# One-column softmax statistics taken for two attention steps at once, and ScalarE's transposed-step copies placed one step later

### What is the reference?

```python
# A
sc = where(mask, q @ k.T * scale, NEG); p = softmax(sc)
a = p[:, :, 0] - lam * p[:, :, 1]; o = a @ v
# B, C, X
p = softmax(q @ k.T * scale + bias_or_mask); o = p @ v
# N
o_c = masked_softmax(q @ k_c.T * scale, cmp_mask) @ v_c
o_s = masked_softmax(q @ k_g.T * scale, key_pos <= t) @ v_g
s_w = q @ k_b.T * scale                    # the window reaches back into zero padding
o_w = masked_softmax(s_w, mask_w) @ v_b
out = g[..., 0:1] * o_c + g[..., 1:2] * o_s + g[..., 2:3] * o_w
```

### Which lines change?

Three things are altered. DVE now works in pairs of steps: it scores both, and only then normalises both steps of the pair before. The one-column operations of a pair (reciprocal, the addition of the padding term in `w`, and the two extra operations of the last `w` tile) become one instruction over two neighbouring columns; normalising waits for the exponential of the second step of its pair. ACT's one-column exponential of the `w` steps is likewise taken once for two columns, and waits for the scores of both. Third, ACT's copy of a transposed step comes one step later in its queue: beside the exponential of step k it copies step k-`lag`, where it was step k-`lag`+1.

```diff
         def act_attention(act, names, o_to):
-            for slot in range(len(seq) + lag - 1):
+            for slot in range(len(seq) + lag):
...
-                        if e.m == "w":
+                        if e.m == "w" and slot % 2 == 0:
+                            act.wait_ge(s_masked, e.s + 2)
                             at = (52 if e.qt == TT - 1 else 8) + e.c
-                            act.activation(st[:, 48 + e.c:49 + e.c], st[:, at:at + 1], ACT.Exp)
+                            act.activation(st[:, 48 + e.c:50 + e.c], st[:, at:at + 2], ACT.Exp)
...
-                t = slot - (lag - 1)
+                t = slot - lag
                 if t >= 0 and seq[t].turned:
...
         def dve_attention(dve, order, names, mask_of, gate_of=None):
-            for slot in range(len(seq) + 1):
-                if slot <= last:
-                    e = seq[slot]
...
-                if slot:
-                    e = seq[slot - 1]
-                    dve.wait_ge(s_exp, e.s + 1)
...
-                        if e.m == "w":
-                            order(dve.scalar_tensor_tensor(st[:, 12 + c:13 + c], st[:, 48 + c:49 + c], C("pads")[:, e.qt:e.qt + 1],
-                                                           st[:, 12 + c:13 + c], ALU.mult, ALU.add))
-                        order(dve.reciprocal(st[:, 16 + c:17 + c], st[:, 12 + c:13 + c]))
...
+            def score(e):
+                dve.wait_ge(s_full, e.s + 1)
...
+                scored = dve.tensor_tensor_reduce(s_[:, 0:n], e.bank[:, 0:n], mask_of(e, n), -1.0,
+                                                  0.0 if e.m == "w" and e.qt < TT - 1 else 3e38, ALU.add, ALU.min,
+                                                  st[:, 8 + e.c:9 + e.c])
+                if e.m == "w" and e.qt == TT - 1:
+                    order(scored)
+                else:
+                    scored.then_inc(s_masked, 1)
+
+            def normalise(a, b):
+                c = a.c
+                dve.wait_ge(s_exp, b.s + 1)
...
+                if a.m == "w":
+                    order(dve.scalar_tensor_tensor(st[:, 12 + c:14 + c], st[:, 48 + c:50 + c], C("pads")[:, a.qt:a.qt + 1],
+                                                   st[:, 12 + c:14 + c], ALU.mult, ALU.add))
+                order(dve.reciprocal(st[:, 16 + c:18 + c], st[:, 12 + c:14 + c]))
+                if a.kind == "A":
+                    order(dve.tensor_tensor(st[:, 17 + c:18 + c], st[:, 17 + c:18 + c], gs[:, 3:4], ALU.mult))
+                for e in (a, b):
+                    s_, n, r = e.Sm, e.n, st[:, 16 + e.c:17 + e.c]
+                    if e.kind == "A" and e.m == 1:
+                        dve.wait_ge(s_norm, a.s + 1)
+                        dve.scalar_tensor_tensor(s_[:, 0:n], s_[:, 0:n], r, a.Sm[:, 0:n], ALU.mult, ALU.add).then_inc(s_norm, 1)
+                    elif e.kind == "N":
+                        dve.tensor_scalar(s_[:, 0:n], s_[:, 0:n], r, gate_of(e), ALU.mult, ALU.mult).then_inc(s_norm, 1)
                     else:
+                        dve.tensor_scalar(s_[:, 0:n], s_[:, 0:n], r, None, ALU.mult).then_inc(s_norm, 1)
+
+            for slot in range(0, len(seq) + 2, 2):
+                for e in seq[slot:slot + 2]:
+                    score(e)
+                if slot <= last and seq[slot].m == "w" and seq[slot].qt == TT - 1:
+                    c = seq[slot].c
+                    order(dve.tensor_scalar(st[:, 52 + c:54 + c], st[:, 8 + c:10 + c], 0.0, None, ALU.min))
+                    dve.tensor_tensor(st[:, 8 + c:10 + c], st[:, 8 + c:10 + c], C("pad_cap")[:, TT - 1:TT].broadcast_to([P, 2]),
+                                      ALU.min).then_inc(s_masked, 2)
+                if slot:
+                    normalise(seq[slot - 2], seq[slot - 1])
```

More of the change, by code:

```diff
@@ L801, in dve_attention @@
             last = len(seq) - 1
-            for slot in range(len(seq) + 1):
-                if slot <= last:
-                    e = seq[slot]
[L805 to L827, removed]
-                if slot:
-                    e = seq[slot - 1]
-                    s_, n, c = e.Sm, e.n, e.c
-                    dve.wait_ge(s_exp, e.s + 1)
-                    if e.m == "c":
-                        v = s_[:, 0:n].rearrange("p (q k) -> p q k", q=TT)
@@ new lines, in score @@
+            def score(e):
+                s_, n = e.Sm, e.n
+                dve.wait_ge(s_full, e.s + 1)
+                if e.m == "c":
+                    order(dve.tensor_tensor(s_[:, 0:n], e.bank[:, 0:n], C("mask_cmp"), ALU.add))
+                    v = s_[:, 0:n].rearrange("p (q k) -> p q k", q=TT)
+                    order(dve.tensor_reduce(st[:, 32:36], v, AX.X, ALU.max))
+                    dve.tensor_tensor(v, v, st[:, 32:36].unsqueeze(2).broadcast_to([P, TT, NC32]), ALU.subtract).then_inc(s_masked, 1)
+                    return
+                if e.kind == "B" and e.qt == 0:
+                    dve.wait_ge(bias_ready, e.i * 2 + e.h + 1)
+                dve.sem_inc(s_taken, 1)
+                scored = dve.tensor_tensor_reduce(s_[:, 0:n], e.bank[:, 0:n], mask_of(e, n), -1.0,
[5 more added lines that the diff above has]
+                    scored.then_inc(s_masked, 1)
@@ L834, in dve_attention @@
+            def normalise(a, b):
+                c = a.c
+                dve.wait_ge(s_exp, b.s + 1)
+                if a.m == "c":
+                    for e in (a, b):
+                        v = e.Sm[:, 0:e.n].rearrange("p (q k) -> p q k", q=TT)
                         order(dve.tensor_reduce(st[:, 36:40], v, AX.X, ALU.add))
@@ L837, in dve_attention @@
                         dve.tensor_tensor(v, v, st[:, 44:48].unsqueeze(2).broadcast_to([P, TT, NC32]), ALU.mult).then_inc(s_norm, 1)
-                    else:
-                        if e.m == "w":
-                            order(dve.scalar_tensor_tensor(st[:, 12 + c:13 + c], st[:, 48 + c:49 + c], C("pads")[:, e.qt:e.qt + 1],
-                                                           st[:, 12 + c:13 + c], ALU.mult, ALU.add))
-                        order(dve.reciprocal(st[:, 16 + c:17 + c], st[:, 12 + c:13 + c]))
[L843 to L854, removed]
```

### What does the profiler show before the change?

One profiled execution on the slowest core, in us unless ns is written; L12 is line 12 of the kernel. 1 busy time (PEld: TensorE's weight loads), 2 busy tenths in 40 slices (PEclk: granted clock), 3 DMA queues, 4 the chain that ended last, 5 costly groups with the idle time before them and its releaser, 6 DMA issues.

```text
span 2409.6 us, 29961 instructions
## 1 busy us (share of the span) xinstructions
PE 2289.7 (95%) x10984; PEld 1813.4 (75%) x10984; DVE 1213.5 (50%) x2216; ACT 976.6 (41%) x1617; POOL 145.3 (6%) x120
## 2 busy tenths in 40 slices
PE   5899999988998999999999999899999999999997
PEld 4788888866766777888888878687555788888886
DVE  4433334574355455443434646853899654433432
ACT  4433223445466423433223421623788543422321
POOL 1000001201010000100000520000000001000011
PEclk8899999988999999999999999999999999999998
DMA  4332332321201232332332372122000233232331
GB/s 178 111 99 83 109 102 70 115 88 35 72 18 48 83 98 93 105 94 85 103 102 79 113 229 79 53 91 88 1 2 2 71 105 105 87 105 87 105 89 50
DMA packets 213470, 206.78 MB, mean 86 GB/s; under 512 B 4833, under 2 KB 194401, under 8 KB 213121
## 3 DMA queue, kind: packets, MB, share of 16 engines
q1 hardware_dynamic: 210368, 192.31, 25.5%
q0 software_dynamic: 3008, 13.24, 1.7%
HBM read 199.25 MB, written 4.19 MB: 84 GB/s over the span
## 4 chain that ended last, share of the span: by engine, by line
PE 82%; DVE 9%; ACT 4%; issue 3%; DMA 1%; POOL 0%; SPq 0%; ACTq 0%; DVEq 0%; POOLq 0%
PE ps L865 25%; PE ps L866 24%; PE ps L867 24%; DVE Sm L820 2%; PE ps L725 2%; PE ps L737 2%; DVE wlo L615 2%; ACT whi L608 1%; PE ps L1036 1%; DMA wraw<-in_w_in 1%; DVE st L842 1%; PE ps L1076 1%; PE ps L1028 1%; DMA xin<-in_x 1%; DVE Sm L849 0%
## 5 line engine op out<-in xcount | busy, mean ns | idle before, releaser
L615 DVE TENSOR_TENSOR wlo<-wraw,whi 128x2048 fp32r<-128x2048 f32 x192 | 440.4, 2294 | 416.1 <-ACT whi L608 416.1
L865 PE MATMUL ps<-hH,whi 128*128 128x512 f32 x1528 | 602.0, 394 | 16.2 <-DVE wlo L615 12.0
L866 PE MATMUL ps<-hL,whi 128*128 128x512 f32 x1528 | 597.3, 391 | 0.0
L867 PE MATMUL ps<-hH,wlo 128*128 128x512 f32 x1528 | 597.1, 391 | 0.0
L608 ACT ACTIVATE whi<-wraw 128x2048 fp32r<-128x2048 f32 x192 | 366.9, 1911 | 445.7 <-PE ps L867 437.9
L865 PEld LDWEIGHTS ps<-hH,whi 128*128 128x128 f32 x1528 | 287.7, 188 | 85.4 <-DVE wlo L615 17.7
L866 PEld LDWEIGHTS ps<-hL,whi 128*128 128x128 f32 x1528 | 288.0, 188 | 61.0 <-issue 1.2
L867 PEld LDWEIGHTS ps<-hH,wlo 128*128 128x128 f32 x1528 | 287.7, 188 | 61.0
L866 PE MATMUL ps<-gL,whi 128*128 128x512 f32 x608 | 236.7, 389 | 0.0
L867 PE MATMUL ps<-gH,wlo 128*128 128x512 f32 x608 | 236.7, 389 | 0.0
L865 PE MATMUL ps<-gH,whi 128*128 128x512 f32 x608 | 236.7, 389 | 0.0
(11 more groups left out here) (333 smaller groups left out, 2653.0 us busy)
## 6 DMA issues: line engine op xcount, KB each, us to landing
wraw<-in_w_in SPq DMA_DIRECT2D x45, 1024.0 KB, 5.0
wraw<-in_ffn_wg SPq DMA_DIRECT2D x22, 1024.0 KB, 5.1
wraw<-in_ffn_wu SPq DMA_DIRECT2D x22, 1024.0 KB, 5.1
wraw<-in_w_up SPq DMA_DIRECT2D x16, 1024.0 KB, 5.4
wraw<-in_w_down SPq DMA_DIRECT2D x16, 1024.0 KB, 5.2
wraw<-in_ffn_wd SPq DMA_DIRECT2D x16, 768.0 KB, 4.6
wraw<-in_w_gate SPq DMA_DIRECT2D x12, 1024.0 KB, 5.0
wraw<-in_ffn_wd SPq DMA_DIRECT2D x16, 640.0 KB, 4.3
```

The source lines that it names most:

```text
L615: dve.tensor_tensor(wlo[s][:, :], wraw[s][:, :], f32(whi[s][:, :]), ALU.subtract).then_inc(w_lo[s], 1)
L865: pe.matmul(o, lh, rh, start=start, stop=False)
L866: pe.matmul(o, lh, rl, start=False, stop=False)
L867: return pe.matmul(o, ll, rh, start=False, stop=stop)
```

### How fast was the old version?

| | |
|---|---|
| time, median of 3 runs | 2411.89 us (2409.61 to 2412.89) |
| profiled execution: time, span | 2411.41 us, 2409.6 us |
| PE busy | 2289.7 us (95%) |
| DVE busy | 1213.5 us (50%) |
| ACT busy | 976.6 us (41%) |
| chain of waits, by engine | PE 82%, DVE 9%, ACT 4%, issue 3%, DMA 1% |
| mean TensorE clock granted | 0.975 |

### What was expected?

The prediction took DVE to bound N, with ACT next, and DVE to wait for scores in B. Terms: 14 + 2 - 10 = 6 us off 2411.9, or 2406 us, range 2392 to 2421.

### Did it help?

Change in run time: +5.8%.

The changed kernel takes 2551.1 us (median of 4 runs, 2543.24 to 2560.18) against 2412.39 us: a ratio of 1.0579, 95% interval 1.0551 to 1.0608. It became 139 us slower.

What follows compares the result with a forecast made beforehand.

Steps and rivals of the forecast that it cites:

- N would gain 14 us: Attention N: of 18.4 us plus about 2.5 us removed on DVE, 14 us was counted as time saved.
- DVE for the limit in N, and ACT for the next one: Attention N: DVE is the bound, 26.79 us busy of 30; ACT, at 26.41 us, becomes the next limit.
- The mechanism that was named: B and C, lag 3: normalise, transpose, score, DVE become serial; 0.4 us more per pair, 7 us in B, 3 in C.
- The rival that was named: N becomes a loop through ACT's later copies, gaining about 4 us; B and C lose 14; about 2420 us; slower 0.24.
- the instructions saved: DVE in N and X: reciprocals of 0.16 us and window additions of 0.215 us removed, 18.4 us, plus about 2.5 us.
- The 2 us expected in A: Attention A: 2 us saved over its 16 pairs.

### Why the prediction failed: PE and DVE were put in series in the longest attention

**The main cause.** The changed kernel took 2551.1 us instead of 2412.4 because DVE now scores two steps before it normalises the two before them, while PE, which in B, C, N and X transposes with a lag of 3 steps, wants the first of those normalised steps, two places back, before it will issue the next pair of scores. The two engines take turns. With that order alone, and every instruction as it had been, the kernel took 2550.6 us; with one scoring instruction moved out of the turn, 2496.4 us; with PE and ACT working one more step behind (lag 4) in the last two attentions (N and X), 2446.0 us. Of the 137.4 us between the two spans, 123.3 lie in N and X.

**The step that failed: N would gain 14 us.** N and X lost 123.3 us instead. The forecast took N to have a lag of 4, at which PE takes steps that DVE normalised a whole pair earlier, and so charged N nothing for the loop. N's lag is 3, as in B and C: the helper tests `kind in "ANX"` and is handed "N0". The timeline of the kernel before shows it (start us, duration us):

```profile
1717.54 0.70 PE L725 MATMUL ps<-kT,q 64*128 64x256 f32 x4
...
1718.17 0.84 PE L737 MATMUL ps<-cst,Sm 128*128 128x128 f32 x3
...
1719.31 0.92 PE L725 MATMUL ps<-kT,q 64*128 64x384 f32 x4
```

Between two pairs of scores PE transposes three blocks: one of a 128-key step and two of a 256-key step. The two steps of a pair have equal lengths, so these two belong to different pairs, which only an odd lag gives.

The forecast also took DVE for the limit in N, and ACT for the next one. In the 30 us from which it read this (1740 to 1770 us), PE was busy 28.62 us, DVE 26.79 and ACT 26.41; in the whole stretch of N and X PE was busy 188.94 of 202.90 us, DVE 178.85 and ACT 161.08. So PE's own work left some 14 us to gain, whatever DVE saved. That is an estimate from the busy times, and no run tested it.

**The mechanism that was named was right, and was applied to the wrong places.** The prediction said that at lag 3 normalise, transpose, score and DVE become one chain, and charged B and C 10 us for it (24 pairs at its 0.4 us give 9.6). Measured: 10.8 us in B, 2.6 between B's last scoring and C, and 3.3 in C, or 16.7. A turn in B went from 2.71 us (679.58 - 676.87, between DVE's first 384-key and first 512-key scoring) to 3.25 us (695.04 - 691.79), where 0.4 us more had been estimated. N and X have 80 pairs to the 24 of B and C; at the 0.4 us of the forecast they would have lost 32 us, enough to turn the sum around.

**The loss per pair in N is larger than in B: 123.3 / 80 = 1.54 us.** In N, DVE had been nearly full, so there was little slack to lose first. A pair of 512-key selected steps took 2.60 us before (1846.02 to 1848.62 between DVE's scorings) and 3.75 us after (1882.76 to 1886.51), at a granted clock of 1.00 and 0.97, so 1.15 us more:

```profile
1846.02 0.69 DVE L820 CUSTOM_DVE_ANT_0 Sm<-ps,cst 128x512 f32<-128x512 f32 x1 [0.30 <-PE ps L725]
...
1848.62 0.69 DVE L820 CUSTOM_DVE_ANT_0 Sm<-ps,cst 128x512 f32<-128x512 f32 x1
...
1882.76 0.69 DVE L818 CUSTOM_DVE_ANT_0 Sm<-ps,cst 128x512 f32<-128x512 f32 x1 [2.04 <-PE ps L725]
...
1886.51 0.69 DVE L818 CUSTOM_DVE_ANT_0 Sm<-ps,cst 128x512 f32<-128x512 f32 x1 [1.46 <-PE ps L725]
```

The rest would be PE's clock. In N and X the mean granted clock fell from 0.97 to 0.77, swinging between its two levels, 2.4 and 1.2 GHz. Two of its falls, between 1841 and 1842 us and between 1848 and 1849 us, came after PE had waited 2.11 and 2.42 us for DVE. The same four matmuls, in two turns of the changed kernel, the first in a window of clock 0.73 and the second in one of 0.97:

```profile
1842.05 2.08 PE L725 MATMUL ps<-kT,q 64*128 64x512 f32 x4
...
1885.20 1.13 PE L725 MATMUL ps<-kT,q 64*128 64x512 f32 x4
```

Since PE stands in the chain, a slower matmul makes the turn longer. An estimate from these rows: at two levels, a mean of 0.77 is 46% of 326.2 us, or 150 us, at the lower one; PE's lines hold about 58% of the chain of waits in the stretch; and about half of PE's time at the lower level is lost there (2.08 us against 1.13), so half of 150 x 0.58, or some 43 us. So about a third of the loss in N and X would be the clock's, and two thirds the loop's. No run held the clock fixed, so the split stays an estimate; with the loop opened by lag 4 the clock was back at 0.96. The Trainium skill, "TensorE: Matmul & The Clock Gate", section "HAM oscillation — how this bites in real kernels", describes a kernel whose waits for DMA between bursts of matmuls put the clock down each time. The trace agrees that it comes down in a kernel with waits (0.77 in the mean); here they are waits for another engine, with DMA at 2% of the stretch.

**The rival that was named had the wrong cause.** "N becomes a loop through ACT's later copies" was given as the way to slower, at 2420 us, with 14 us lost in B and C (16.7 measured). N did become a loop, but not through the copies: the changed kernel with the copies put back alone took 2564.3 us. Only once the loop was open did the copies' place show: 13.2 us in N and X, 218.4 against 205.2.

**What was right: the instructions saved.** Two columns cost what one does: 162 ns against 160 for the reciprocal, 216 against 215 for the addition, and DVE is busy 22.8 us less in all, 160 instructions fewer. The Trainium skill, "VectorE: DVE Perf Modes", section "The TRN2 errata — SBUF-src ops pay a fixed extra latency per instruction", says that VectorE's operations on SBUF pay a fixed cost per instruction, so that many small tiles pay it each time; these pairs agree. But the saving did not become time. The changed kernel with lag 4 and ACT's copies in their old place took 205.2 us for N and X, and the kernel before with lag 4 took 201.2, though DVE was busy some 17 us less (161.36 us in a window of 210 against 178.63 in one of 204): it waited for scores instead, 30.0 us against 6.0. Counting the removed instructions of a full engine as time, even with a discount, assumed that its inputs would come sooner, and they did not. What in the pairwise order still delays those inputs was not isolated. The 2 us expected in A did not show either (136.0 against 135.8 us from A's first score to B); A, whose lag is 4, did not slow down either.

### What carries over to other kernels?

Before reordering one engine's work in a pipeline, write down the order of the engine that feeds it and the one that it feeds, from the trace and not from the helper's text, and look for the oldest result that the next input needs; moving one producer half a pair later can close a loop through the queues of two engines. Batching small instructions over two steps needs the consumer to be a full batch behind: here a lag of one and a half batches cost 123.3 us in N and X, and a lag of two 15.5, of which 13.2 went with ACT's later copies. And a saving on a full engine is worth at most what the other engines and their waits leave, PE's busy time included: a matching fall of its busy time and rise of its waits is how the trace says that it bought nothing.

### What was not expected of the hardware?

PE's clock followed the loop, in an attention that runs without weight transfers (DMA share 0.02 to 0.03). Over N and X its mean granted level was 0.97 in the kernel before (202.9 us), 0.96 in the changed kernel with lag 4 (218.4 us), 0.85 with one scoring instruction out of the turn (276.8 us), 0.77 in the changed kernel (326.2 us), 0.76 with DVE's order alone changed (328.7 us) and 0.74 with ACT's copies put back alone (333.4 us). Four score matmuls went from 1.13 to 2.08 us.
